# The first modulation on TensorE in 32-column groups, and a first stage without GpSimd

**Profiler page.** How to read it: one execution, slowest core, us unless ns; L and a number is a source line. 1 busy time by engine, 2 the same in 40 slices (tenths; PEclk the granted TensorE clock), 3 DMA queues, 4 the chain that set the end, 5 groups by cost and what they waited for, 6 DMA issues and landing times.

```text
span 1062.1 us, 11638 instructions; the slowest of 8 cores (1042.4 to 1062.1 us)
## 1 busy us (share of the span) xinstructions
PE 914.9 (86%) x3932; PEld 695.4 (65%) x3935; DVE 824.6 (78%) x911; ACT 520.0 (49%) x717; POOL 134.7 (13%) x122
## 2 busy tenths in 40 slices
PE   6348777779998895899999998978999999999997
PEld 2246566657577774777876675756888676766665
DVE  1797888883576766797888886878998887787877
ACT  4303333334443433124434335767777666666764
POOL 1770333335300004000000001000000000000000
PEclk9668888888999996998999999999999999999999
DMA  9678667673477997998898799986999999999995
GB/s 268 195 198 261 210 209 211 207 214 102 162 251 237 279 264 241 300 285 298 256 320 265 247 313 301 303 312 222 332 322 337 322 334 323 322 340 316 335 321 212
DMA packets 79818, 285.31 MB, mean 269 GB/s; under 512 B 9061, under 2 KB 9317, under 8 KB 78991
## 3 DMA queue, kind: packets, MB, share of 16 engines
q1 hardware_dynamic: 79760, 284.58, 83.5%
HBM read 284.00 MB, written 0.54 MB: 268 GB/s over the span
## 4 chain that ended last, share of the span: by engine, by line
DMA 36%; PE 27%; DVE 21%; issue 10%; ACT 6%; SPq 1%; DVEq 0%; another core or an unknown queue 0%; ACTq 0%
DMA stage<-in_weights 27%; PE PS L590 7%; DVE acc L1332 7%; PE PS L591 7%; PE PS L592 7%; DMA stage<-in_ada 5%; DMA stage<-in_w_first 4%; DVE wlo L1310 4%; ACT whi L989 2%; DVE h1t L1362 2%; DVE hlo L1367 1%; PE PS L756 1%; PE PS L674 1%; PE PS L842 1%; DVE wlo_x L1310 1%
## 5 line engine op out<-in xcount | busy, mean ns | idle before, releaser
L989 ACT ACTIVATE whi<-stage 128x1024 fp32r<-128x1024 f32 (+1 forms) x183 | 189.6, 1040 | 243.7 <-DMA stage<-in_weights 182.8
L1310 DVE TENSOR_TENSOR wlo<-stage,whi 128x1024 fp32r<-128x1024 f32 (+1 forms) x183 | 220.7, 1214 | 71.5 <-ACT whi L989 65.5
L1332 DVE SCALAR_TENSOR_TENSOR acc<-stage,silu_c,acc 128x512 f32<-128x512 f32 (+1 forms) x210 | 215.5, 1074 | 29.1 <-DMA stage<-in_ada 27.9
L590 PE MATMUL PS<-hhi,whi 128*128 128x512 f32 x200 | 83.6, 418 | 12.8 <-DVE wlo L1310 11.7
L1310 DVE TENSOR_TENSOR wlo_x<-stage,whi_x 128x1024 fp32r<-128x1024 f32 x63 | 77.1, 1223 | 18.7 <-ACT whi_x L989 14.7
L1310 DVE TENSOR_TENSOR wlo_y<-stage,whi_y 128x1024 fp32r<-128x1024 f32 x63 | 77.1, 1223 | 18.4 <-ACT whi_y L989 15.6
L591 PE MATMUL PS<-hlo,whi 128*128 128x512 f32 x200 | 78.8, 394 | 0.0
L592 PE MATMUL PS<-hhi,wlo 128*128 128x512 f32 x200 | 78.7, 393 | 0.0
L989 ACT ACTIVATE whi_x<-stage 128x1024 fp32r<-128x1024 f32 x63 | 66.7, 1059 | 22.6 <-DMA stage<-in_weights 18.5
L989 ACT ACTIVATE whi_y<-stage 128x1024 fp32r<-128x1024 f32 x63 | 66.7, 1058 | 20.2 <-DMA stage<-in_weights 15.1
L590 PE MATMUL PS<-whi,h2hi 128*128 128x512 f32 x176 | 72.1, 410 | 4.7 <-DVE wlo L1310 2.6
(11 more groups left out here) (353 smaller groups left out, 1951.0 us busy)
## 6 DMA issues: line engine op xcount, KB each, us to landing
stage<-in_weights SPq DMA_DIRECT2D x316, 512.0 KB, 17.5
stage<-in_ada SPq DMA_DIRECT2D x176, 512.0 KB, 6.1
stage<-in_w_first SPq DMA_DIRECT2D x32, 384.0 KB, 5.1
xk<-in_x_keys SPq DMA_DIRECT2D x4, 1024.0 KB, 13.5
stage<-in_w_cmp SPq DMA_DIRECT2D x8, 512.0 KB, 4.6
rel<-line_d SPq DMA_DIRECT2D x8, 256.0 KB, 8.4
xq<-in_x_own_t SPq DMA_DIRECT2D x1, 1024.0 KB, 21.5
x<-in_x_own SPq DMA_DIRECT2D x1, 1024.0 KB, 9.3
```

The source lines that it names most:

```text
L590: mm(o, s_hi, m_hi, start=start, stop=False)
L989: f(whi[c][:, 0:width(c)], src[:, 0:width(c)], ACT.Copy).then_inc(w_hi, 1)
L1310: v.tensor_tensor(wlo[c][:, 0:n], src[:, 0:n], whi[c][:, 0:n].bitcast(F32), ALU.subtract).then_inc(w_lo, 1)
L1332: v.scalar_tensor_tensor(out=part, in0=w, scalar=silu_c[:, k:k + 1], in1=part, op0=ALU.mult, op1=ALU.add).then_inc(ada_acc, 1)
```

**Starting point.**

- median of 3 runs: 1059.99 us (1056.88 to 1066.18)
- profiled execution, slowest core: span 1062.1 us
- TensorE busy: 914.9 us, 86%
- VectorE busy: 824.6 us, 78%
- ScalarE busy: 520.0 us, 49%
- GpSimd busy: 134.7 us, 13%
- HBM read: 284.00 MB, 268 GB/s over the span

**Computes.**

```python
mod = (silu(c) @ ada_w + ada_b)[:, None, :]              # 2048 x (6 * 2048) weights
sh1, sc1, g1, sh2, sc2, g2 = split(mod, 6)
h = rms_norm(x, norm1_gain) * (1 + sc1) + sh1
proj = h @ w_in                                           # fox q, k, v, forget; nsa q, k, v, gates
... fox attention (8 heads), native sparse attention (8 heads, 2 kv heads)
x = x + g1 * (y @ w_out)
h2 = rms_norm(x, norm2_gain) * (1 + sc2) + sh2
x = x + g2 * ((silu(h2 @ w_gate) * (h2 @ w_up)) @ w_down)
```

**Modification.** The first modulation moves from VectorE to TensorE. A new tile cz holds silu(c) for each row step in column 0 of 32 columns, the others zero. Each chunk of ada weights now holds two row steps of 512 columns, and each is the moving side of one f32 matmul with a 32-column stationary side, whose output goes to one of four groups of 32 PSUM partitions; four matmuls with four different groups follow each other, and 16 make a pair's modulation. ScalarE copies the bank to asum, and TensorE sums it over the partitions with ones as before.

The partial values p are no longer copied by ScalarE and added by GpSimd: VectorE adds each from PSUM to nv, and all of them, and the mod results, take turns in bank 6. GpSimd's multiplications of x by the norm move to VectorE, fused with the scale (h_scale); hlo comes from one fused operation in place of h1t and a subtraction, and hhi from ScalarE with the bias alone. TensorE's order within a pair interleaves key tiles, value tiles and the next pairs' modulation. All of x is loaded ahead of the first ada chunk, the first stage has 10 stage slots in place of 5, and value weights come ahead of key weights, in doubled whi and wlo buffers. The order of the later chunks is the same. The core of the diff:

```diff
+    out = [("ada", a) for a in range(BCH)] + [("split", c) for c in range(4)] + [("ada", a) for a in range(BCH, BCH + 4)]
+    for b in range(1, PAIRS):
+        for i in range(4):
+            a = BCH * b + 4 + 2 * i
+            out += [("ada", n) for n in (a, a + 1) if n < NFIRST_ADA] + [("split", 4 * b + i)]
...
-            s = (0, 1, "a", "b")[c % 4]
+            s = (("a", "b"), ("c", "d"))[c // 4 % 2][c % 4] if c % 4 < 2 else c % 4 - 2
...
-        acc = [at(f"acc{i}", [P, 2, CHUNK], F32, r) for i, r in enumerate((RACC, RNK))]
+        acc = at("acc", [P, 2, CHUNK], F32, RACC)
+        asum = at("asum", [P, S], F32, RNK + 8192)
+        cz = at("cz", [P, KT, 32], F32, RNK + 10240)
...
+        stage_at += [RACC, RACC + 4096, G + 12288, RNK, RNK + 4096]
...
+        take(6, "ssx", "mod0")
+        for pr in range(PAIRS):
+            take(6, *(f"p{pr}{t}" for t in range(3)), *([f"mod{pr + 1}"] if pr + 1 < PAIRS else []),
+                 *(f"p{pr}{t}" for t in range(3, 6)))
+        take(6, "nq0", "nq0T", "hidT", "gates", "ada0", "kcss", *(f"t{u}" for u in range(24)), "h2T2", "down0")
+        take(7, "ssq", *(f"first{b}" for b in range(PAIRS)))
...
             sp.dma_start(par[:, :], A["par"]).then_inc(par_in, 16)
-            x_part(0)
-            x_part(1)
+            for i in range(5):
+                x_part(i)
...
+            def first_value(pr, t):
+
+                c0 = 4 * pr
+                if t == 0:
+                    pe.wait_ge(w_lo, c0 + 2)
+                    pe.wait_ge(h_lo, 4 * pr + 4)
+                o = begin(f"p{pr}{t}")
+                for kk in range(2):
+                    k, wh, wl = 2 * pr + kk, whi[c0 + kk], wlo[c0 + kk]
+                    if t < 4:
+                        rows_ = slice(P * t, P * (t + 1))
+                        last = split3(o, hhi[:, k, rows_], hlo[:, k, rows_], wh[:, 0:CW], wl[:, 0:CW], kk == 0, kk == 1)
+                    else:
+                        cols = slice(CW + P * (t - 4), CW + P * (t - 3))
+                        last = split3(o, wh[:, cols], wl[:, cols], hhi[:, k, :], hlo[:, k, :], kk == 0, kk == 1)
+                    if t == 5:
+                        last.then_inc(w_used, 1)
+                if t < 5:
+                    last.then_inc(part_pe, 1)
+
+            def first_ada(b, i):
+
+                if b >= PAIRS:
+                    return
+                if i == 0:
+                    begin(f"first{b}")
+                for j in range(2):
+                    a = BCH * b + 2 * i + j
+                    w = staged(pe, "ada", a)
+                    for r in range(2):
+                        g = 2 * j + r
+                        last = mm(PS[32 * g:32 * g + 32, use[f"first{b}"][0], :], cz[:, 4 * i + g, :],
+                                  w[:, CW * r:CW * (r + 1)], start=i == 0, stop=i == 3)
+                    last.then_inc(ada_used, 1)
...
+            def first_sum(b):
+                if b >= PAIRS:
+                    return
+                pe.wait_ge(first_sb, b + 1)
+                mod_columns(begin(f"mod{b}"), asum, 4).then_inc(mod_pe, 1)
+
+            pe.wait_ge(silu_done, 1)
+            for i in range(4):
+                first_ada(0, i)
+            first_sum(0)
+            first_ada(1, 0)
+            first_ada(1, 1)
             pe.wait_ge(tab_in, 5 * 16)
             n = NLINE // 2
             for i in range(2):
                 mm(PS[0:NH, i, 0:n], relb[:, :], onehot[:, n * i:n * (i + 1)], start=True, stop=True).then_inc(line_pe, 1)
-
-
-            def first_sum(b):
-                pe.wait_ge(ada_sum, b + 1)
-                mod_columns(begin(f"mod{b}"), acc[b % 2], 2 * FIRST_WIDTHS[b]).then_inc(mod_pe, 1)
-
-            first_sum(0)
-            for b, w in enumerate(FIRST_WIDTHS):
-                pairs = range(FIRST_K[b] // 2, (FIRST_K[b] + w) // 2)
-                for pr in pairs:
-                    first_keys(2 * pr)
-                    first_keys(2 * pr + 1)
-                    if pr == pairs[-1] and b + 1 < banks:
-                        first_sum(b + 1)
-                    first_values(pr)
+            for pr in range(PAIRS):
+                for u in range(3):
+                    first_key(pr, u)
+                first_value(pr, 0)
+                first_ada(pr + 1, 2)
+                first_key(pr, 3)
+                first_value(pr, 1)
+                first_ada(pr + 1, 3)
+                first_key(pr, 4)
+                first_value(pr, 2)
+                first_key(pr, 5)
+                first_key(pr, 6)
+                first_sum(pr + 1)
+                first_key(pr, 7)
+                first_value(pr, 3)
+                first_ada(pr + 2, 0)
+                first_key(pr, 8)
+                first_value(pr, 4)
+                first_ada(pr + 2, 1)
+                for u in range(9, 12):
+                    first_key(pr, u)
+                first_value(pr, 5)
...
+            def first_out(b):
+
+                act.wait_ge(ada_used, BCH * (b + 1))
                 if b:
-                    hi(4 * b)
-                    hi(4 * b + 1)
-                    partials_out(b - 1, (0,))
-
-                act.wait_ge(mod_done, b + 1)
+                    act.wait_ge(mod_pe, b)
+                f(asum[:, :], bank_of(f"first{b}"), ACT.Copy).then_inc(first_sb, 1)
+                act.wait_ge(first_sb, b + 1)
+                act.sem_inc(bank_free[7], 1)
...
+            for b in range(1, PAIRS):
+                hi(4 * b)
+                hi(4 * b + 1)
+                first_out(b)
+                hi(4 * b + 2)
                 h_high(2 * b)
-                if b:
-                    partials_out(b - 1, (1, 2))
...
+            v.tensor_copy(cz[:, :, 0], silu_c[:, :]).then_inc(silu_done, 1)
...
+            def h_scale(k):
+
+                for src, r in ((xq, rb[:, S:S + P]), (xk, rb[:, 0:S])):
+                    last = v.scalar_tensor_tensor(out=src[:, k, :], in0=src[:, k, :], scalar=mod[:, 1, k:k + 1], in1=r,
+                                                  op0=ALU.mult, op1=ALU.mult)
+                last.then_inc(x_normed, 1)
...
             def h_low(k):
 
-                dve.wait_ge(x_normed, k + 1)
-                for cols, src in ((slice(S, S + P), xq), (slice(0, S), xk)):
-                    last = v.tensor_scalar(h1t[:, k % 4, cols], src[:, k, :], mod[:, 1, k:k + 1], mod[:, 0, k:k + 1],
-                                           ALU.mult, ALU.add)
-                then(last)
                 dve.wait_ge(h_hi, 2 * k + 2)
-                for dst, cols, high in ((hqlo, slice(S, S + P), hqhi), (hlo, slice(0, S), hhi)):
-                    v.tensor_tensor(dst[:, k, :], h1t[:, k % 4, cols], high[:, k, :].bitcast(F32), ALU.subtract
-                                    ).then_inc(h_lo, 1)
+                for dst, src, high in ((hqlo, xq, hqhi), (hlo, xk, hhi)):
+                    v.scalar_tensor_tensor(out=dst[:, k, :], in0=src[:, k, :], scalar=mod[:, 0, k:k + 1],
+                                           in1=high[:, k, :].bitcast(F32), op0=ALU.add, op1=ALU.subtract
+                                           ).then_inc(h_lo, 1)
+
+            def partial(pr, t):
+
+                if t < 5:
+                    dve.wait_ge(part_pe, 5 * pr + t + 1)
+                else:
+                    dve.wait_ge(w_used, 4 * pr + 4)
+                dst, o = nv[:, t, :] if t < 4 else nvc[:, t - 4, :], bank_of(f"p{pr}{t}")
+                if pr:
+                    dve.wait_ge(part_sum, 6 * (pr - 1) + t + 1)
+                    v.tensor_tensor(dst, o, dst, ALU.add).then_inc(part_sum, 1)
+                else:
+                    v.tensor_copy(dst, o).then_inc(part_sum, 1)
+                dve.wait_ge(part_sum, 6 * pr + t + 1)
+                dve.sem_inc(bank_free[6], 1)
 
             def ada_summed(b):
 
-                sums = acc[b % 2 if b < banks else 0]
-                n = 2 * P * FIRST_WIDTHS[b] if b < banks else CHUNK
-                dve.wait_ge(ada_acc, ada_block_end(b))
-                v.tensor_tensor(sums[:, 0, 0:n], sums[:, 0, 0:n], sums[:, 1, 0:n], ALU.add).then_inc(ada_sum, 1)
-
-            for b in range(banks):
-                n = len(first_chunks(b))
-                if b == 1:
-                    first_modulation(0)
-                    for k in range(FIRST_WIDTHS[0]):
-                        h_low(k)
-                for i, a in enumerate(first_chunks(b)):
-                    ada(a)
-                    behind = weights_behind(b).get(i, ())
-                    if i < 2:
-                        for c in behind:
-                            lo(c)
-                    if b > 1 and i == 1:
-                        first_modulation(b - 1)
-                    if b > 1 and 0 <= i - 2 < FIRST_WIDTHS[b - 1]:
-                        h_low(FIRST_K[b - 1] + i - 2)
-                    if i >= 2:
-                        for c in behind:
-                            lo(c)
-                ada_summed(b)
-            cs = first_weights(banks - 1)
```

(148 more changed lines are left out.)

123 lines of the change are left out of this document (35 added, 88 removed).

**Forecast.** After the change DMA (18.2 us a pair) or TensorE was to bound the first stage, at 22 us a pair with waits. A 40 us gain less 5 us for later stages gave 1060 - 35 = 1025 us, range 1006 to 1054.

**Effect.** The changed kernel took 1034.07 us (median of 6 runs, 1026.21 to 1061.01), the kernel before 1060.35 us (6 runs).

What follows compares the result with a forecast made beforehand.

Steps and rivals of the forecast that it cites:

- the step that the forecast named: First stage: the change takes the acc steps, 11.5 us of 30 for 15 of them, and most of h1t off VectorE.
- VectorE's own need: First stage after the change: about 15 us a pair, including six added PSUM additions at 0.8 us each.
- 22 us a pair: First stage pace after the change, with DMA at 18.2 us or TensorE bounding and some waits, in place of 27.4.
- 2.8 us of f32 matmuls: TensorE, first stage: 16 new matmuls a pair at 0.71 us, 2.8 us if four column groups overlap, 11.4 if not.
- waits on the one bank of partial sums: First stage: some waits on the single bank, within the 22 us a pair; no separate size given.
- the tail: End of the first stage, after the last pair's start: TensorE's 37 us, expected unchanged.
- The first pair was to start at 45 us: First stage start: x and first modulation weights, 9.4 MB, landed by 34 us, then sum, modulation and split.
- the last was to start at 199: First stage: last pair starts at 45 + 7 x 22 = 199 us, against 239.5 before.
- 239.5 us for TensorE's start on the last pair: First stage of the kernel before: the time TensorE took up the last pair, set against 199 us.
- the 40 forecast: First stage: gain of 40 us from the last pair starting at 199 us in place of 239.5.
- The 5 us taken off for later stages: After the first stage: 5 us of the gain lost to a later stage refilling its slots.
- The other side: First stage: column groups run serially, clock near 0.8; 31 us a pair, kernel 1080 us; chance of slower 0.08.

**Why the prediction was right.**

**The main cause.** The forecast was 1025 us, and the kernel took 1028.3. The first stage of the kernel before went at the pace of VectorE and of what VectorE waited for; the change took the load off VectorE, and TensorE, full at full clock, now sets the pace. VectorE was busy for 26 of each 30 us and a pair of row steps took 27.4 us in the middle of the stage on the slowest core. TensorE's granted clock of 0.78 there was not what held it: between 131 and 187 us no matmul stands in the chain of waits, only VectorE's steps, the weight splits and the landing of a weight chunk. Now VectorE needs 16.3 of 30 us, TensorE 30.0 of 30, and a pair takes 22.2 us on every core. The mark at the end of the first stage (`fl`, VectorE's first operation on the forget columns) moved from 273.8 to 240.0 us as a mean over the cores, 33.8 us, and the kernel got 32 us faster (1028.3 against 1060.35 us, by the ratio 0.9698). Of the 33.8 us, 14.9 fall in the start, up to the second pair's modulation (82.1 to 67.2 us), and 18.5 in the six pairs from there on (151.7 to 133.2 us).

**The share of the move to TensorE.** With the first modulation's multiply-and-adds put back on VectorE and all else as changed, the kernel took 1043.74 us (ratio 0.9846) and `fl` came at 255.5 us: 15.6 of the 33.8 us were gone, though TensorE had less to do. This is the step that the forecast named, and for the pairs it holds: without the move the six pairs took 151.3 us, as long as before (151.7), and with it 133.2. The gain of the start is another: it stayed without the move (64.7 us up to the second pair's modulation). What the new order of TensorE's work, the doubled weight buffers and the earlier loads of x give was not tested by itself.

**What the forecast didn't see: why VectorE was full.** It counted the 16 multiply-and-adds of the modulation (acc) a pair at their measured 0.8 us, and took GpSimd's removal only as work that VectorE gets. But much of VectorE's time was GpSimd in its way. In the start this cost most: in the kernel before with 8 stage slots VectorE came to the second pair's modulation at 79.9 us, and at 63.8 us with GpSimd's multiplications of x left out; an acc step took about 1.2 us beside them and 0.74 us without. In the pairs it was GpSimd's additions of the partial values: with 8 slots a pair of the kernel before took 23.9 us; with GpSimd's multiplications and additions also left out it took 17.9 us on core 0, all acc steps still on VectorE, and the kernel 1007.36 us. The steps' lengths account for it: 14 acc steps at 921 in place of 745 ns are 2.5 us, two h1t of 128x128 at 1146 in place of 341 ns 1.6 us, two of 128x512 at 1034 in place of 540 ns 1.0 us; hqlo (0.79 against 0.29 us) and hlo (0.86 against 0.68) bring the sum to 6.4 us, and 23.9 less 6.4 is 17.5 us. VectorE's own need was forecast at 15 us a pair and is 12.1 in the changed kernel (16.3 of 30, times 22.2). That it is for the most part the instructions side by side and not the signals was shown by giving the signals at once and letting GpSimd work on for nobody: 22.4 us a pair, 4.5 of the 6.0 us. A busy VectorE in a profile is therefore not a VectorE with that much work. The Trainium skill has this as a rule: in "SBUF — State Buffer", section "Who interferes with whom", GpSimd shares a pair of ports with VectorE under an exclusive lock, and a VectorE instruction with two SBUF inputs contends with a GpSimd instruction that reads SBUF, as does one in a two-port mode, which a tensor_scalar can enter. The traces agree: acc and hlo have two SBUF inputs; h1t is a tensor_scalar, whose 384 columns more cost 0.20 us (540 ns for 128x512, 341 for 128x128) where those of hlo over hqlo cost 0.39 (684 and 292), and it was lengthened by up to 1 us, no more than GpSimd's own instruction (1.5 us) runs. The weight splits, which have two SBUF inputs but fell where GpSimd was idle in these pairs, kept their 0.95 us.

**This was spent again.** Leaving GpSimd's work out altogether is not the change. The change puts that work on VectorE (six additions of 0.69 us from PSUM and two scalings a pair, one bank for all partial sums), and with the modulation still on VectorE the pair is at 25.3 us, `fl` at 255.5 us, against 17.9 to 20.0 us and 218.7 us in the kernel before with 8 slots and GpSimd's work left out. Only with the modulation gone too does VectorE have room.

**Slots.** The forecast did not price them. In the kernel before with 8 slots in place of 5 `fl` came 15.5 us earlier (258.3 us) and the kernel took 1045.8 and 1048.3 us in its two fastest runs: with 5, each pair paid 5 to 7 us for its last weight chunk to land, 7.0 on core 0, where a pair took 27.4 us, and 5.2 on core 6, where it took 25.5. These shares don't add up to the whole, as each frees the same chain; in the changed kernel 6 slots in place of 10 keep the 22.2 us a pair and cost only a later start (`fl` 250.5 us).

**22 us a pair, right by two errors.** Measured 22.2. The forecast had 2.8 us of f32 matmuls and let waits on the one bank of partial sums fill the pair up to 22. There are no waits: TensorE is busy for 30.00 of 30 us. 72 matmuls at 0.227 us (22 of them start from 205.21 to 209.97 us) are 16.3 us, the sum over partitions 0.8, and what is left, 5.1 us, are four steps of four f32 matmuls at 1.3 us each, where 0.7 was taken. With one column group for all 16 matmuls, a pair took 32.6 us, so a step cost 3.8 us: side by side the four run 3.0 times as fast. The Trainium skill, "TensorE: Matmul & The Clock Gate", section "🔬 Part 3: Packing small matmuls — row/col tiling", has small matmuls in different column groups run at the same time, 2.38 times as fast for three of 512 columns; the runs here agree, with 3.0 times for four.

**The start and the tail, two errors that cancel.** The first pair was to start at 45 us and started at 53.3; the last was to start at 199 and started at 208.6. In the chain TensorE first takes two steps of the next pair's modulation, and waits 10.9 us for the last of those chunks. The queue, which TensorE's first step let go on at 32.6 us, issued two weight chunks, the five small tables and three modulation chunks first, and this one at 37.6 us (changed kernel, core 0: start, duration, what):

```profile
30.34 1.08 issue
31.43 1.12 PE PS L608 x8
...
37.57 10.91 DMA stage<-in_ada
48.48 0.04 issue
48.52 1.05 PE PS L608 x4
49.58 1.19 PE PS L702 x4
```

Against that the tail was shorter: from 208.6 us to `fl` at 240.0 are 31.4 us, where the kernel before had 40.4 from 239.5 to 279.9. The forecast took 239.5 us for TensorE's start on the last pair; 152 matmul records follow up to 276.5 us, and one pair (72) and the small chunk (48) are only 120 of them, so TensorE was still a good part of a pair behind there. By one event in both kernels, VectorE taking up the last pair's modulation, the tail is 40.0 and 39.5 us as means over the cores: it did not change. The gain at the mark on core 0 was 39.9 us, by luck the 40 forecast. The 5 us taken off for later stages were not lost there: from `fl` to the end the runs of this study took 774 to 782 us, the kernel before 778. What kept the kernel's gain at 32 us is that the other cores had less to gain than core 0, on which the forecast was built: 33.8 us on average.

**The other side.** The way to a slower kernel was that the column groups run one after another at a clock near 0.8, 1080 us. The mechanism is real: with one group the kernel took 1117.43 us. The price was too low: its 31 us a pair left out the sum over partitions and took 11.4 us for the 16 matmuls, which took 15.3, and it divided by 0.9 and not by 0.8. The clock did not stay near 0.8: in the changed kernel, with TensorE full, it was granted 1.00.

**A correction.** The description of the kernel before gives four multiply-and-adds for a 512 KB chunk; they are two of 512 columns, 16 a pair.

**What to carry to other kernels.**

When VectorE looks full, compare the length of one of its instructions with the same form where GpSimd is idle before moving arithmetic about; here 6 of 24 us a pair, and 16 us of the start, were GpSimd's work standing in its way. A multiply-and-add over partitions with a vector can go to an otherwise idle TensorE as a 32-column stationary, and four such matmuls to four column groups cost a third of what they cost in one. Mark one event that all versions share and read it on every core: the slowest core of one trace overstated the gain by 6 us. Then split the stage by a second event: half of a gain can lie in a start that no figure of a pair shows.

**What the runs showed that was not expected.**

- A VectorE instruction of 128x128 that takes 0.34 us took 1.15 us on average while GpSimd added 128x512 tiles of 1.5 us each.
- With the load off VectorE, the clock granted in the first stage went from 0.78 to 1.00; but in the kernel before with 8 slots and GpSimd's work left out (x unscaled, no f32 matmuls of the modulation), four of the eight cores (2, 3, 6, 7) were granted 0.81 with TensorE full, and took 20.0 us a pair where core 0, granted 1.00, took 17.9.
- The kernel before differed by 15.6 us between its cores at the end of the first stage (264.3 to 279.9); with 8 slots by 2.7 us.
